# Stick-breaking values of eight heads as two 512-column blocks ahead of four pairs of heads, on one NeuronCore

## The chip, the cores and the metric

The kernel runs on one NeuronCore of one Trainium2 chip. The metric is the device time of one execution in microseconds (us), lower being better. The other seven cores of the chip take no part.

## What is computed

Two decoder layers over 256 positions of width 2048. The change lies in the second layer's stick-breaking attention, 16 heads of 128 columns each:

```python
u = h @ w_in_odd[o]                          # (256, 2048) @ (2048, 8192)
q, k, v, gate = jnp.split(u, 4, axis=-1)
...
z = jnp.einsum('bhtd,bhsd->bhts', qb, kb).astype(jnp.float32) * scale
mask = jnp.arange(t1)[None, :] < jnp.arange(t0, t1)[:, None]
log_beta = jax.nn.log_sigmoid(z)
log_keep = jnp.where(mask, jax.nn.log_sigmoid(-z), 0.0)
rev = jnp.cumsum(log_keep[..., ::-1], axis=-1)[..., ::-1] - log_keep
A = jnp.where(mask, jnp.exp(log_beta + rev), 0.0)
outs.append(jnp.einsum('bhts,bhsd->bhtd', A.astype(vb.dtype), vb))
...
x = x + (att * jax.nn.silu(gate)) @ w_out_odd[o]
```

Everything else of the two layers (pooling mixer, gated recurrence, cross-attention, norms) is the same before and after.

## The kernel before

Every projection is cut into chunks: 2048 rows of weight by 256 columns, one after the other, 136 of them (`C_KV0` = 0 to `C_END` = 136; the stick-breaking layer's input projection is chunks `C_SB` = 80 to 111). A chunk is cut into four pieces of four 128-row tiles. A piece passes through four engines:

- SP starts the transfer of the raw weights into `raw[:, p]`, once the piece of the chunk before has been converted (`lo_ready`).
- ACT writes the rounded high part (`split_hi`, L579), once the transfer has landed and PE has finished piece p of the chunk before (`piece_done`): `wpair` holds one chunk only.
- DVE writes the low part, raw minus high (`split_lo`, L842).
- PE multiplies (`piece`, L266 and L269): for each row tile two matmuls of 512 columns (high weights with high and low activations side by side) and two of 256 columns (low weights with high activations).

On ACT and DVE the work beside the conversions is hung into "slots": `slot(c, steps)` walks through the four pieces of chunk c while it converts chunk c+1, and runs a step after the conversion of the piece that the step names (`END`: before the conversion of the last piece, when the step waits for the whole chunk on PE). On PE the same is done by `hooks`. So the order of work on every engine is written out by hand, and every engine runs its own list strictly in order.

The stick-breaking layer is an engine loop of eight iterations, one for each pair of heads, with four chunks: queries, keys, values, gate. Within an iteration: `logits` (PE, L507 and L509, after piece 1 of the values chunk); `softplus` (a load of the activation table, L781, then Abs, Exp and Ln on ACT, L784 to L790, and two operations on DVE, L1218 and L1222); `cumulate` (DVE, scans L1229 and subtraction L1234, after piece 2); `weights` (Exp on ACT, L795, and a masked product on DVE, L1240, after piece 0 of the gate chunk); `turn` (six transposes on PE, L516, after piece 2 of the gate chunk); `turned` (copies on ACT, L800); `mix_values` (PE, L524 and L526, after piece 3); and the gate: `take` sums the two halves of the product in PSUM (L861), DVE scales (L1250), ACT takes the sigmoid (L804, with its own table load), DVE multiplies twice (L1255, L1258), ACT rounds (L806), DVE writes the low part into `ypair` (L1260), from which the output projection (`out_stage`, `C_OUT1`) multiplies.

The cross-attention's values (stage `kv`, just ahead of this stage) are computed in another form, `wide_piece` (L309): a block of 512 weight columns, 2048 rows deep, passes as two chunks of 1024 rows, and for each row tile there are six matmuls of 512 columns each, whose outputs are row-major. Two banks of PSUM hold one block.

At the entry of the stage PE waits for a count of evacuations (`evac_done` at 81) that only the first of the last two evacuations of the `kv` stage (L910, banks 2 and 3) brings up; the banks that it writes next, 0 and 1, were evacuated a block earlier.

Of the kernel before, what the change touches and what calls it, by code (L numbers as in the profile page):

```python
# [28 lines left out]
P = 128  # L29
# [42 lines left out]
def build(nc, x, mem, params, consts, inv_count, pool_w, w_in_even, w_out_even, w_in_odd, w_out_odd,  # L72
          xa_wq, xa_wkv, xa_wo, out, stop=None):
    with ExitStack() as ctx:
# [72 lines left out]
        sb_q, sb_k, sb_v, sb_sg = view(0, 2, S), view(512, 2, S), view(1024, 2, S), view(1536, 2, S)  # L147
# [24 lines left out]

        block = ctx.enter_context(nc.Block())
# [9 lines left out]
        def _(sp):  # L183
# [10 lines left out]
            def wide(c0, w):  # L194
                for e in range(4):
                    for half in range(2):
                        for p in range(NP):
                            c, k = c0 + 8 + 2 * e + half, 8 * half + 2 * p
                            sp.wait_ge(lo_ready, c * 4 + (p + 1))
                            sp.dma_start(raw[:, p].rearrange("p (a b) n -> p a (b n)", a=2),  # L200
                                         w[:, k:k + 2, D + e * 2 * CH:D + (e + 1) * 2 * CH]).then_inc(raw_in[p], 16)
# [21 lines left out]
            wide(C_KV0, W_kv[0])  # L223
# [14 lines left out]
            wide(C_KV1, W_kv[1])  # L238
# [15 lines left out]
        def _(pe):  # L254
# [37 lines left out]
            def kv(c0, first=0, ready=None):  # L292
                with pe.Fori(first, 4, 1) as it:
                    for j in range(2):
                        chunk(it * 2 + (c0 + j), j, ypair, "T", ready if j == 0 else None)
                for e in range(4):
                    for half in range(2):
                        for p in range(NP):
                            wide_piece(c0 + 8 + 2 * e + half, e, half, p)

            def wide_piece(c, e, half, p):
                if half == p == 0:
                    pe.wait_ge(evac_done, c + 1 if e == 0 else c)
                pe.wait_ge(lo_ready, c * 4 + (p + 5))
                for a in range(2):
                    k = 8 * half + 2 * p + a
                    for x_part, w_part in ((0, 0), (0, 1), (1, 0)):
                        for r in range(2):
                            last = mm(ps[:, 2 * (e % 2) + r, :].rearrange("p (b n) -> p b n", b=2),  # L309
                                      ypair[:, k, x_part, r * P:(r + 1) * P],  # L310
# [192 lines left out]
            with pe.Fori(0, 8, 1) as it:  # L503
                def logits():
                    pe.wait_ge(s["sb_kr"], it + 1)
                    for h in range(2):
# [3 lines left out]
                           start=False, stop=True, skip_group_check=True).then_inc(s["sb_z"], 1)  # L510

                def turn():
                    for h in range(2):
                        pe.wait_ge(s["sb_am"], it * 2 + (h + 1))
# [4 lines left out]
                def mix_values():  # L519
                    pe.wait_ge(s["sb_vr"], it + 1)  # L520
                    pe.wait_ge(s["sb_at"], it * 2 + 2)
                    for h in range(2):
                        v = slice(h * P, (h + 1) * P)
# [49 lines left out]
        def _(act):  # L573
# [205 lines left out]
            with act.Fori(0, 8, 1) as it:  # L779
                def softplus():  # L780
                    nc.scalar.preload_act_table_set("natural_log_exp_and_others")  # L781
                    for h in range(2):
                        act.wait_ge(s["sb_z"], it * 2 + (h + 1))
                        fn(sb_l[:, h, :], ps[:, 4 + h, 0:3 * P], ACT.Abs).then_inc(s["sb_abs"], 1)  # L784
                    for h in range(2):
                        act.wait_ge(s["sb_abs"], it * 2 + (h + 1))
                        fn(sb_l[:, h, :], sb_l[:, h, :], ACT.Exp, scale=-1.0).then_inc(s["sb_exp"], 1)
                    for h in range(2):
                        act.wait_ge(s["sb_exp"], it * 2 + (h + 1))
                        fn(sb_l[:, h, :], sb_l[:, h, :], ACT.Ln, bias=1.0).then_inc(s["sb_ln"], 1)  # L790

                def weights():
                    for h in range(2):
                        act.wait_ge(s["sb_log"], it * 2 + (h + 1))
                        fn(sb_a[:, h, :], sb_rc[:, h, :], ACT.Exp).then_inc(s["sb_aexp"], 1)  # L795

                def turned():
                    for h in range(2):
                        act.wait_ge(s["sb_tr"], it * 2 + (h + 1))
                        fn(sb_at[:, h, :], ps[:, 4 + h, 0:3 * P], ACT.Copy).then_inc(s["sb_at"], 1)  # L800

                def gate():
                    act.wait_ge(s["sb_gate"], it + 1)
                    fn(sb_sg, tmp[:, 1], ACT.Sigmoid).then_inc(s["sb_gsig"], 1)  # L804
                    act.wait_ge(s["sb_y"], it + 1)
                    fn(ypair[:, bass.ds(it * 2, 2), 0, :], tmp[:, 1], ACT.Copy).then_inc(s["y_hi"], 1)  # L806

                c = it * 4 + C_SB
                slot(c)
                slot(c + 1)  # L810
                slot(c + 2, ((1, softplus),))
                slot(c + 3, ((0, weights), (2, turned), (3, gate)))

            out_stage(C_OUT1)
# [20 lines left out]
        def _(dve):  # L835
# [368 lines left out]
            with dve.Fori(0, 8, 1) as it:  # L1204
                c = it * 4 + C_SB

                def queries():
                    take(c, 0, tmp[:, 0])
                    v.scalar_tensor_tensor(sb_q, tmp[:, 0], SB_SCALE, rs_row2, ALU.mult, ALU.mult).then_inc(s["sb_qr"], 1)

                def keys():
                    take(c + 1, 1, tmp[:, 1])
                    v.tensor_tensor(sb_k, tmp[:, 1], rs_row2, ALU.mult).then_inc(s["sb_kr"], 1)

                def softplus():
                    for h in range(2):
                        dve.wait_ge(s["sb_ln"], it * 2 + (h + 1))
                        v.scalar_tensor_tensor(sb_sp[:, h, :], ps[:, 4 + h, 0:3 * P], 0.0, sb_l[:, h, :],  # L1218
                                               ALU.max, ALU.add).then_inc(s["sb_sp0"], 1)
                    for h in range(2):  # L1220
                        dve.wait_ge(s["sb_sp0"], it * 2 + (h + 1))
                        v.tensor_tensor(sb_sp[:, h, :], sb_sp[:, h, :], const("sb_mask"), ALU.mult).then_inc(s["sb_sp1"], 1)  # L1222

                def cumulate():
                    for h in range(2):
                        dve.wait_ge(s["sb_sp1"], it * 2 + (h + 1))
# [5 lines left out]
                    for h in range(2):  # L1232
                        dve.wait_ge(s["sb_cum"], it * 2 + (h + 1))
# [3 lines left out]
                def weights():  # L1237
                    for h in range(2):
                        dve.wait_ge(s["sb_aexp"], it * 2 + (h + 1))
# [3 lines left out]
                def values():  # L1243
                    take(c + 2, 0, tmp[:, 0])
                    v.tensor_tensor(sb_v, tmp[:, 0], rs_col2, ALU.mult).then_inc(s["sb_vr"], 1)

                def gate():
                    t = tmp[:, 1]
                    take(c + 3, 1, t)
                    v.tensor_tensor(t, t, rs_row2, ALU.mult).then_inc(s["sb_gate"], 1)  # L1250

                def outputs():
                    t = tmp[:, 1]
                    dve.wait_ge(s["sb_gsig"], it + 1)
                    v.tensor_tensor(t, t, sb_sg, ALU.mult).then_inc(s["sb_gg"], 1)  # L1255
                    dve.wait_ge(s["sb_gg"], it + 1)
                    dve.wait_ge(s["sb_av"], it + 1)
                    v.tensor_tensor(t, ps[:, 6, :].rearrange("p (a b) -> p a b", a=2), t, ALU.mult).then_inc(s["sb_y"], 1)  # L1258
# [159 lines left out]
```

## Time and profile before

| | |
|---|---|
| time, median of 3 runs | 1649.04 us (1648.74 to 1649.05) |
| span of the profiled execution, first to last instruction | 1647.2 us |
| PE busy | 1633.7 us, 99% of the span |
| DVE busy | 1154.7 us, 70% |
| ACT busy | 796.1 us, 48% |
| stick-breaking stage on PE, first projection matmul to the first of the output projection | 958.25 to 1342.46, 384.2 us |

The profiled execution has no time beside its span; the runs' median lies 1.8 us above it, which is the part of an execution outside the first and last instruction. Busy means that an instruction of the engine is under way; in a view of time each row is one instruction or a merged group of like ones, with its start and duration, and in square brackets the idle time of that engine just ahead and what ended it.

### The profile page before, as it was taken

What the parts mean: (1) busy time and instruction counts of PE and PEld (TensorE: products, weight loads), DVE (VectorE), ACT (ScalarE), POOL (GpSimd) and SP (SyncE); (2) the same over time, 40 slices, a digit from 0 to 9 for tenths busy, and PEclk for the clock granted to TensorE, in tenths of its full rate; (3) what the DMA queues carried; (4) which work ended last, traced back from release to release, by engine and by line L of the source; (5) the groups of instructions that cost most, each with busy time, mean ns of one, the idle gap of its engine ahead of it and who ended that gap; (6) DMA issues with size and microseconds to landing.
All of it is one profiled execution on the core that took longest, in us unless ns stands there. A gap on an engine that the chain in (4) does not pass through costs nothing.

```text
span 1647.2 us, 25993 instructions
## 1 busy us (share of the span) xinstructions
PE 1633.7 (99%) x9492; PEld 1424.3 (86%) x9492; DVE 1154.7 (70%) x1269; ACT 796.1 (48%) x939; POOL 183.8 (11%) x126
## 2 busy tenths in 40 slices
PE   8999999999999999999999999999999999999998
PEld 7888888888888888988888888888888888888887
DVE  8855597777776777767765557767667777677664
ACT  6633434465554455445433345555555554455433
POOL 0000060000004310043100000000000003400043
PEclk9999999999999999999999999999999999999999
DMA  9666755555556554457666665556555556555363
GB/s 311 200 192 192 230 179 167 179 169 163 166 166 190 185 173 142 149 171 232 189 186 196 193 182 175 168 165 189 158 186 182 175 174 187 179 171 158 116 204 115
DMA packets 274680, 296.58 MB, mean 180 GB/s; under 512 B 9024, under 2 KB 255936, under 8 KB 274624
## 3 DMA queue, kind: packets, MB, share of 16 engines
q1 hardware_dynamic: 274480, 295.73, 58.3%
q8 instruction: 38, 0.62, 0.2%
q14 instruction: 18, 0.15, 0.0%
q10 hardware_dynamic: 144, 0.07, 0.0%
HBM read 293.68 MB, written 2.10 MB: 180 GB/s over the span
## 4 chain that ended last, share of the span: by engine, by line
PE 96%; DVE 2%; DMA 1%; ACT 1%; issue 1%; DVEq 0%; SPq 0%; ACTq 0%
PE ps L266 53%; PE ps L269 26%; PE ps L309 11%; PE ps L383 1%; PE ps L364 1%; DMA raw<-xa_wkv 1%; DVE wpair L842 1%; PE ps L509 0%; PE ps L524 0%; PE ps L423 0%; PE ps L516 0%; PE ps L374 0%; PE ps L446 0%; PE ps L478 0%; PE ps L473 0%
## 5 line engine op out<-in xcount | busy, mean ns | idle before, releaser
L842 DVE TENSOR_TENSOR wpair<-raw,wpair 128x1024 fp32r<-128x1024 f32 x544 | 700.8, 1301 | 306.0 <-ACT wpair L579 303.2
L579 ACT ACTIVATE wpair<-raw 128x1024 fp32r<-128x1024 f32 x544 | 574.5, 1059 | 698.1 <-PE ps L269 583.2
L266 PE MATMUL ps<-xpair,wpair 128*128 128x512 f32 x1920 | 607.6, 398 | 1.0 <-DVE xv L910 1.0
L266 PE MATMUL ps<-ypair,wpair 128*128 128x512 f32 x1528 | 481.1, 396 | 2.9 <-DVE wpair L842 2.9
L269 PEld LDWEIGHTS ps<-xpair,wpair 128*128 128x128 f32 x1920 | 361.0, 188 | 84.8
L269 PE MATMUL ps<-xpair,wpair 128*128 128x256 f32 x1920 | 378.1, 278 | 0.0
L269 PEld LDWEIGHTS ps<-ypair,wpair 128*128 128x128 f32 x1528 | 287.3, 188 | 67.5
L269 PE MATMUL ps<-ypair,wpair 128*128 128x256 f32 x1528 | 300.6, 278 | 0.0
L266 PEld LDWEIGHTS ps<-xpair,wpair 128*128 128x128 f32 x1920 | 293.1, 189 | 2.9 <-issue 2.0
L266 PEld LDWEIGHTS ps<-ypair,wpair 128*128 128x128 f32 x1528 | 232.6, 189 | 3.9 <-issue 3.2
L309 PE MATMUL ps<-wpair,ypair 128*128 128x512 f32 x768 | 174.5, 389 | 0.0
L309 PEld LDWEIGHTS ps<-wpair,ypair 128*128 128x128 f32 x768 | 144.1, 188 | 29.8
L1324 POOL TENSOR_TENSOR scratch<-xT,par 128x512 f32 (+1 forms) x24 | 42.3, 1764 | 825.1 <-DVE xT L996 825.1
L861 DVE TENSOR_REDUCE tmp<-ps 128x512 f32<-128x1024 f32 x88 | 107.5, 1222 | 31.2 <-PE ps L269 31.0
L266 PE MATMUL ps<-wpair,xpair 128*128 128x512 f32 x384 | 122.4, 400 | 0.0
L269 PEld LDWEIGHTS ps<-wpair,xpair 128*128 128x128 f32 x384 | 72.2, 188 | 17.0
L269 PE MATMUL ps<-wpair,xpair 128*128 128x256 f32 x384 | 75.6, 278 | 0.0
L266 PEld LDWEIGHTS ps<-wpair,xpair 128*128 128x128 f32 x384 | 59.1, 189 | 0.4
L1310 POOL TENSOR_TENSOR acc<-acc,sq 128x512 f32<-128x512 f32 x31 | 54.7, 1764 | 2.4
L1000 DVE TENSOR_TENSOR xpair<-scratch,xpair 128x512 f32 (+1 forms) x24 | 17.9, 745 | 42.3 <-ACT xpair L607 42.3
L607 ACT ACTIVATE xpair<-scratch 128x512 f32 (+1 forms) x24 | 15.2, 633 | 66.1 <-POOL scratch L1324 66.1
L994 DVE TENSOR_TENSOR xT<-ps,xT 128x512 f32 (+1 forms) x31 | 21.4, 690 | 24.7 <-PE ps L269 24.7
(186 smaller groups left out, 908.2 us busy)
## 6 DMA issues: line engine op xcount, KB each, us to landing
raw<-xa_wkv SPq DMA_DIRECT2D x128, 512.0 KB, 4.5
raw<-w_in_odd SPq DMA_DIRECT2D x128, 512.0 KB, 3.9
raw<-w_in_even SPq DMA_DIRECT2D x96, 512.0 KB, 3.7
raw<-xa_wq SPq DMA_DIRECT2D x64, 512.0 KB, 3.5
raw<-xa_wo SPq DMA_DIRECT2D x64, 512.0 KB, 3.6
raw<-w_out_even SPq DMA_DIRECT2D x32, 512.0 KB, 4.1
raw<-w_out_odd SPq DMA_DIRECT2D x32, 512.0 KB, 4.2
xkT<-mem SPq DMA_DIRECT2D x8, 512.0 KB, 6.8
```

What stands on the lines that cost most here:

```text
L266: mm(ps[:, 2 * parity + j, :], still[:, k, 0, j * P:(j + 1) * P], move[:, k].rearrange("p h n -> p (h n)"), start=(k == 0), stop=False)
L269: last = mm(ps[:, 2 * parity + j, S:2 * S], still[:, k, 1, j * P:(j + 1) * P], move[:, k, 0], start=False, stop=(k == KT - 1))
L309: last = mm(ps[:, 2 * (e % 2) + r, :].rearrange("p (b n) -> p b n", b=2), ypair[:, k, x_part, r * P:(r + 1) * P], wpair[:, KP * p + 2 * a: ...
L364: last = mm(ps[:, 4, r * S:(r + 1) * S], xq_qp[:, k, q_part, r * P:(r + 1) * P], ypair[:, bass.ds(h * 4 + k, 1), k_part, :].rearrange("p a ...
L383: last = mm(ps[:, 6 + b // 2, (b % 2) * S:(b % 2 + 1) * S], xq_v[:, m, v_part, b * P:(b + 1) * P], xq_pt[:, m, p_part, :], start=(m == 0 a ...
L579: fn(wpair[:, KP * p:KP * (p + 1), 0, :], raw[:, p], ACT.Copy).then_inc(hi_ready, 1)
L842: v.tensor_tensor(wpair[:, kp, 1, :], raw[:, p], wpair[:, kp, 0, :].bitcast(F32), ALU.subtract).then_inc(lo_ready, 1)
L861: v.tensor_reduce(dst, ps[:, 2 * parity:2 * parity + 2, :].rearrange("p j (h n) -> p j n h", h=2), AX.X, ALU.add).then_inc(evac_done, 1)
L994: v.tensor_tensor(xT[:, blk, :], both[:, :, 0], xT[:, blk, :], ALU.add).then_inc(s["x_half"], 1)
L1000: v.tensor_tensor(xpair[:, bass.ds(it * 4 + 2 * j, 2), 1, :], out_xg, xpair[:, bass.ds(it * 4 + 2 * j, 2), 0, :].bitcast(F32), ALU.subtrac ...
L1310: ins = g.tensor_tensor(acc[:], acc[:], sq[:], ALU.add)
L1324: g.tensor_tensor(dst, xT[:, blk, :], gb, ALU.mult).then_inc(s["xg_ready"], 1)
```

## The change

The values projection leaves the loop. For pairs 0 to 3, and again for pairs 4 to 7, a wide stage of four chunks comes first (two blocks of 512 columns, that is the values of eight heads), and then each pair has three chunks: queries, keys, gate. The stage still has 32 chunks. The values lie in a larger `sb_v`. The loop is written out for eight pairs on all engines.

The steps of a pair move as follows. `logits`, `softplus` and `cumulate` are now in the gate chunk, with the gate's `take` and scaling at its end, and its sigmoid on ACT behind the conversion of the last piece. `weights`, `turn`, `turned`, `mix_values` and the last products run in the next chunk: the next pair's queries (for pair 3 the first wide chunk, for pair 7 the first chunk of the output projection, where `turn` stands after piece 0 and `mix_values` after piece 1, and `weights` is pulled forward to the end of the gate chunk).

The core of the diff:

```diff
+        def sb_chunk(i, j):
+            return C_SB + 16 * (i // 4) + 4 + 3 * (i % 4) + j
...
-            with sp.Fori(0, 8, 1) as it:
-                for j in range(4):
-                    load_chunk(it * 4 + (C_SB + j), W_ino, it * CH + j * D)
+            for i in range(8):
+                if i % 4 == 0:
+                    wide(C_SB + 4 * i, W_ino, 2 * D + i * CH, blocks=2)
+                for j, base in enumerate((0, D, 3 * D)):
+                    load_chunk(sb_chunk(i, j), W_ino, base + i * CH)
...
-                c = it * 4 + C_SB
-                chunk(c, 0, xpair, "T", (xpair_ready, 16))
-                chunk(c + 1, 1, xpair, "T")
-                chunk(c + 2, 0, xpair, "N", hooks=((1, logits),))
-                chunk(c + 3, 1, xpair, "T", hooks=((2, turn), (3, mix_values)))
-
-            out_stage(C_OUT1, (ypair_ready, 32))
+            pe.wait_ge(xpair_ready, 24)
+            for i in range(8):
+                tail = sb_tail(i - 1, 2, 3) if i else ()
+                if i % 4 == 0:
+                    c = C_SB + 4 * i
+                    for e in range(2):
+                        for half in range(2):
+                            for p in range(NP):
+                                wide_piece(c + 2 * e + half, xpair, e, half, p, c + 1 if i and e == 0 else c + 2 * e)
+                                for at, work in tail:
+                                    if e == half == 0 and at == p:
+                                        work()
+                    tail = ()
+                chunk(sb_chunk(i, 0), sb_parity(i, 0), xpair, "T", hooks=tail, evacuated=0 if i % 4 == 0 else 1)
+                chunk(sb_chunk(i, 1), sb_parity(i, 1), xpair, "T")
+                chunk(sb_chunk(i, 2), sb_parity(i, 2), xpair, "T", hooks=((1, sb_logits(i)),))
+
+            out_stage(C_OUT1, (ypair_ready, 32), hooks=sb_tail(7, 0, 1))
...
-                slot(c + 2, ((1, softplus),))
-                slot(c + 3, ((0, weights), (2, turned), (3, gate)))
+            for i in range(8):
+                tail = ((0, sb_weights(i - 1)),) + sb_tail(i - 1, 2, 3) if i else ()
...
+                slot(sb_chunk(i, 0), tail)
+                slot(sb_chunk(i, 1))
+                slot(sb_chunk(i, 2), ((1, sb_softplus(i)),) + (((3, sb_weights(i)),) if i == 7 else ()) + ((3, sb_sigmoid(i)),))
...
-                slot(c, ((END, queries),))
-                slot(c + 1, ((END, keys),))
-                slot(c + 2, ((1, softplus), (2, cumulate), (END, values)))
-                slot(c + 3, ((0, weights), (END, gate), (3, outputs)))
+                slot(sb_chunk(i, 0), ((END, sb_queries(i)),) + tail)
+                slot(sb_chunk(i, 1), ((END, sb_keys(i)),))
+                slot(sb_chunk(i, 2), ((1, sb_softplus(i)), (2, sb_cumulate(i)), (END, sb_gate(i)))
+                     + (((3, sb_weights(i)),) if i == 7 else ()))
```

How the instructions stand, at three places. First PE at the entry of the stage: L309 before (L317 after) are the wide matmuls of the cross-attention's values from `ypair`, L266 and L269 (L274 and L277) those of a piece. Before:

```order
L309 MATMUL ps<-wpair,ypair 128x512 x384
L503 UNCONDITIONAL_BRANCH
L503 ISA
L260 ISA
L266 MATMUL ps<-xpair,wpair 128x512 x2
L269 MATMUL ps<-xpair,wpair 128x256 x2
```

and after:

```order
L317 MATMUL ps<-wpair,ypair 128x512 x384
L317 MATMUL ps<-wpair,xpair 128x512 x192
L274 MATMUL ps<-xpair,wpair 128x512 x2
L277 MATMUL ps<-xpair,wpair 128x256 x2
L274 MATMUL ps<-xpair,wpair 128x512 x2
```

The loop's entry is gone, and four chunks of wide matmuls (192) stand ahead of the first queries.

Second, ACT from the end of one pair's softplus on. Before, L790 is the Ln, L579 a conversion, L795 the Exp of `weights`, L800 the copies of `turned`, L804 the sigmoid (rows that only handle registers belong to the loop):

```order
L790 ACTIVATE scratch<-scratch 128x384 x2
L578 REGISTER_ALU
L579 ACTIVATE wpair<-raw 128x4x256
L578 REGISTER_ALU
L579 ACTIVATE wpair<-raw 128x4x256
L577 ISA
L578 ISA
L579 ACTIVATE wpair<-raw 128x4x256
L795 ACTIVATE scratch<-scratch 128x384 x2
...
L804 ACT_TABLE_LOAD
L804 ACTIVATE scratch<-tmp 128x512
```

and after (L812 the Ln, L601 a conversion, L825 the sigmoid, L819 the Exp of `weights`, L832 the copies, L836 the rounding of the output):

```order
L812 ACTIVATE scratch<-scratch 128x384 x2
L601 ACTIVATE wpair<-raw 128x4x256 x2
L825 ACT_TABLE_LOAD
L825 ACTIVATE scratch<-tmp 128x512
L601 ACTIVATE wpair<-raw 128x4x256
L819 ACT_TABLE_LOAD
L819 ACTIVATE scratch<-scratch 128x384 x2
L601 ACTIVATE wpair<-raw 128x4x256 x2
L832 ACTIVATE scratch<-ps 128x384 x2
L601 ACTIVATE wpair<-raw 128x4x256
L836 ACTIVATE ypair<-tmp 128x2x256
```

The sigmoid and its table load now stand between the conversion of the last piece and that of the next first piece, ahead of the Exp, and the Exp has a table load of its own.

Third, PE at the start of the output projection. Before, the last `mix_values` (L524, L526) stands ahead of the loop's end and the projection from `ypair` follows:

```order
L524 MATMUL ps<-scratch 128x256
L526 MATMUL ps<-scratch 128x128
L524 MATMUL ps<-scratch 128x256
L526 MATMUL ps<-scratch 128x128
L503 REGISTER_ALU
L503 COMPARE_AND_BRANCH
L266 MATMUL ps<-ypair,wpair 128x512 x2
L269 MATMUL ps<-ypair,wpair 128x256 x2
```

and after:

```order
L274 MATMUL ps<-ypair,wpair 128x512 x2
L277 MATMUL ps<-ypair,wpair 128x256 x2
L526 MATMUL ps<-cst,scratch 128x128 x6
L274 MATMUL ps<-ypair,wpair 128x512 x2
L277 MATMUL ps<-ypair,wpair 128x256 x2
...
L534 MATMUL ps<-scratch 128x256
L536 MATMUL ps<-scratch 128x128
```

The last pair's transposes (L526 after) stand behind one piece of the projection (four row tiles) and its `mix_values` (L534, L536) behind two.

## Rows read from the trace of the kernel before

**Rows 1.** The page: busy time of the engines; the chain's shares.

```profile
PE 1633.7 (99%) x9492; PEld 1424.3 (86%) x9492; DVE 1154.7 (70%) x1269; ACT 796.1 (48%) x939; POOL 183.8 (11%) x126
...
PE 96%; DVE 2%; DMA 1%; ACT 1%; issue 1%; DVEq 0%; SPq 0%; ACTq 0%
```

**Rows 2.** Who waited for whom on PE, 956 to 1400: total, times, longest.

```profile
PE ps L266 <- DVE xv L910: 1.0, 1, 1.0
```

**Rows 3.** PE in order of time: the wide stage and one iteration (start, duration).

```profile
869.98 87.23 PE L309 MATMUL ps<-wpair,ypair 128*128 128x512 f32 x384
958.25 0.70 PE L266 MATMUL ps<-xpair,wpair 128*128 128x512 f32 x2 [1.04 <-DVE xv L910]
...
969.48 0.63 PE L266 MATMUL ps<-xpair,wpair 128*128 128x512 f32 x2
...
980.62 0.63 PE L266 MATMUL ps<-wpair,xpair 128*128 128x512 f32 x2
...
993.10 0.62 PE L266 MATMUL ps<-xpair,wpair 128*128 128x512 f32 x2
...
1001.46 0.93 PE L516 MATMUL ps<-cst,scratch 128*128 128x128 f32 x6
1002.15 0.71 PE L266 MATMUL ps<-xpair,wpair 128*128 128x512 f32 x2
...
1005.04 0.59 PE L524 MATMUL ps<-scratch 128*128 128x256 f32 x2
```

**Rows 4.** All transposes of the stage on PE (duration ns min/median/max).

```profile
L516 PE MATMUL ps<-cst,scratch x48: 271/273/329, 1001.5 to 1338.3; 128*128 128x128 f32 x48
```

**Rows 5.** DVE in order of time, same iteration.

```profile
995.73 1.00 DVE L1234 TENSOR_TENSOR scratch<-ps,scratch 128x384 f32<-128x384 f32 x2
996.64 1.22 DVE L861 TENSOR_REDUCE tmp<-ps 128x512 f32<-128x1024 f32 x1
997.89 0.69 DVE L1245 TENSOR_TENSOR scratch<-tmp,rs 128x512 f32<-128x512 f32 x1
998.50 2.35 DVE L842 TENSOR_TENSOR wpair<-raw,wpair 128x1024 fp32r<-128x1024 f32 x2
1000.77 1.02 DVE L1240 SCALAR_TENSOR_TENSOR scratch<-scratch,cst 128x384 f32<-128x384 f32 x2
...
1009.00 0.69 DVE L1258 TENSOR_TENSOR tmp<-ps,tmp 128x512 f32<-128x512 f32 x1
```

**Rows 6.** ACT in order of time, same iteration.

```profile
993.29 1.06 ACT L579 ACTIVATE wpair<-raw 128x1024 fp32r<-128x1024 f32 x1 [1.06 <-PE ps L269]
996.08 1.06 ACT L579 ACTIVATE wpair<-raw 128x1024 fp32r<-128x1024 f32 x1 [1.73 <-PE ps L269]
997.05 0.92 ACT L795 ACTIVATE scratch<-scratch 128x384 f32<-128x384 f32 x2
...
1005.24 1.06 ACT L579 ACTIVATE wpair<-raw 128x1024 fp32r<-128x1024 f32 x1 [1.76 <-PE ps L269]
1006.32 1.28 ACT L804 ACT_TABLE_LOAD   x1
1007.61 0.63 ACT L804 ACTIVATE scratch<-tmp 128x512 f32<-128x512 f32 x1
1009.82 0.63 ACT L806 ACTIVATE ypair<-tmp 128x512 f32 x1 [1.58 <-DVE tmp L1258]
```

**Rows 7.** DVE busy in three slots (keys, values, gate); columns as on the page.

```profile
969.48:980.62 11.14, 11.14 (x66) 9.72 (x65) 6.73 (x6) 4.25 (x4) 0.00 (x0) 1.00 0.64 190
980.62:993.10 12.48, 12.48 (x75) 10.97 (x74) 7.70 (x10) 7.93 (x11) 0.00 (x0) 1.00 0.58 174
993.10:1006.27 13.17, 13.17 (x81) 11.52 (x79) 11.96 (x16) 6.86 (x9) 0.00 (x0) 1.00 0.51 157
```

**Rows 8.** PE's first matmuls of the program (duration ns min/median/max).

```profile
L402 PE MATMUL ps<-sq x18: 379/598/796, 1.5 to 7.4; 128*128 128x256 f32 x18
```

**Rows 9.** The last stretch: length, busy time by engine, granted clock 0.80.

```profile
1640.00:1647.00 7.00, 1.01 (x10) 0.77 (x8) 2.15 (x4) 1.84 (x4) 0.00 (x0) 0.80 0.75 300
```

More of the change, by code:

```diff
@@ L500, in _, with sb_logits, work @@
             kv(C_KV1, first=1)
-            with pe.Fori(0, 8, 1) as it:
-                def logits():
-                    pe.wait_ge(s["sb_kr"], it + 1)
+            def sb_logits(i):
+                def work():
+                    pe.wait_ge(s["sb_kr"], i + 1)
                     for h in range(2):
@@ L808, in _, with output_hi @@
[L808 to L814 removed]
+                def output_hi():
+                    act.wait_ge(s["sb_y"], i + 1)
+                    fn(ypair[:, 2 * i:2 * i + 2, 0, :], tmp[:, sb_parity(i, 2)], ACT.Copy).then_inc(s["y_hi"], 1)
+                return ((turn_at, turned), (hi_at, output_hi))
@@ new lines, in _ @@
+            for i in range(8):
+                tail = ((0, sb_weights(i - 1)),) + sb_tail(i - 1, 2, 3) if i else ()
+                if i % 4 == 0:
+                    for t in range(4):
+                        slot(C_SB + 4 * i + t, tail if t == 0 else ())
+                    tail = ()
+                slot(sb_chunk(i, 0), tail)
+                slot(sb_chunk(i, 1))
+                slot(sb_chunk(i, 2), ((1, sb_softplus(i)),) + (((3, sb_weights(i)),) if i == 7 else ()) + ((3, sb_sigmoid(i)),))
@@ L1202, in _, with sb_values, work, sb_queries @@
             kv(C_KV1, first=1)
[L1204 to L1215, printed above, removed]
+            def sb_values(c, e, n):
+                def work():
+                    dve.wait_ge(piece_done, (c + 1) * 4 + 8)
+                    for r in range(2):
+                        last = v.tensor_scalar(sb_v[:, r, e * 512:(e + 1) * 512], ps[:, 2 * e + r, :], rs_col[:, r:r + 1], None, ALU.mult)
+                        last.then_inc(evac_done, 1)
+                    dve.wait_ge(evac_done, c + 4)
+                    v.nop().then_inc(s["sb_vr"], 1)
+                return work
+            def sb_queries(i):
+                def work():
+                    c, t = sb_chunk(i, 0), tmp[:, sb_parity(i, 0)]
+                    take(c, sb_parity(i, 0), t)
+                    v.scalar_tensor_tensor(sb_q, t, SB_SCALE, rs_row2, ALU.mult, ALU.mult).then_inc(s["sb_qr"], 1)
+                return work
+            def sb_keys(i):
+                def work():
+                    c, t = sb_chunk(i, 1), tmp[:, sb_parity(i, 1)]
+                    dve.wait_ge(ypair_ready, 32 + i)
+                    take(c, sb_parity(i, 1), t)
+                    v.tensor_tensor(sb_k, t, rs_row2, ALU.mult).then_inc(s["sb_kr"], 1)
+                return work
+            def sb_softplus(i):
+                def work():
                     for h in range(2):
-                        dve.wait_ge(s["sb_ln"], it * 2 + (h + 1))
+                        dve.wait_ge(s["sb_ln"], i * 2 + (h + 1))
                         v.scalar_tensor_tensor(sb_sp[:, h, :], ps[:, 4 + h, 0:3 * P], 0.0, sb_l[:, h, :],
@@ new lines, in sb_outputs @@
+                return work
+            for i in range(8):
+                tail = ((0, sb_weights(i - 1)), (3, sb_outputs(i - 1))) if i else ()
+                if i % 4 == 0:
+                    c = C_SB + 4 * i
+                    slot(c, tail)
+                    slot(c + 1, ((END, sb_values(c, 0, i)),))
+                    slot(c + 2)
+                    slot(c + 3, ((END, sb_values(c + 2, 1, i)),))
+                    tail = ()
+                slot(sb_chunk(i, 0), ((END, sb_queries(i)),) + tail)
+                slot(sb_chunk(i, 1), ((END, sb_keys(i)),))
+                slot(sb_chunk(i, 2), ((1, sb_softplus(i)), (2, sb_cumulate(i)), (END, sb_gate(i)))
+                     + (((3, sb_weights(i)),) if i == 7 else ()))
```

113 lines of the change are left out of this document (64 added, 49 removed).

## The prediction

> **What bounds the kernel now.** The page comes first [rows 1]: PE is busy for 1633.7 of 1647.2 us and the chain that ended last lies on PE for 96%. DVE has 70% and ACT 48%, so neither is the bound on average. The view of waits says whether PE stands still where the change works: between 956 and 1400 us it has one idle stretch, 1.0 us at the entry of the stick-breaking stage [rows 2]. PE's order of time shows the rest of the stage without a gap, the boundaries of the engine loop included. So the change can gain only by making PE's own work shorter or by removing that 1.0 us, and it loses whatever new time PE waits.
>
> The averages hide what matters: how close PE is to waiting. PE's rows give the clock of an iteration [rows 3]. Keys run from 969.48 to 980.62 (11.14 us, a piece 2.79), values to 993.10 with the logits inside, gate to 1006.27 with transposes and value products inside. The transposes begin at 1001.46, which is 993.10 plus three pieces (8.36): PE arrives just there by itself. What it needs then is the masked weights. DVE computes them from 1000.77 to 1001.79 [rows 5], a head in about 0.55, so the first head is ready at 1001.32, 0.14 us ahead of the transposes, and the second head at 1001.79, just as three transposes (0.35) have passed. All 48 transposes last 271 to 329 ns [rows 4], so PE never waits visibly. The reader is to see that this hand-over has no slack: each microsecond by which weights come later is a microsecond of PE.
>
> **The sum, part by part.**
>
> *Wide matmuls.* Before the stage 384 wide matmuls take 87.23 us with the last one's run-out [rows 3]; their starts are some 0.2267 us apart, so 48, which is one chunk's worth of columns, take 10.88. A chunk in pieces takes 11.14. Eight chunks change form: 8 x 0.26 = -2.1 us. The operand is `xpair` in place of `ypair`, of the same shape; the bounds are 0 (if nothing comes of it here) and -2.1, and I take -2.1 as the nearest row has the same instruction.
>
> *The entry.* PE waits 1.04 us because it counts an evacuation of banks that it does not write next. The first wide block waits for one count less, reached a block earlier. That is -1.0; if part of it is the loop's entry it goes too, as the loop goes. Bounds -0.8 and -1.04.
>
> *No loop.* The boundaries cost PE nothing [rows 2], so removing them gains nothing there. Longer code must be fetched; the 384 unrolled wide matmuls run without idle time [rows 3]. Zero. SP issues as many transfers of as many bytes, in the order of the chunks, each a whole chunk ahead; zero, as long as the conversions keep that distance (a piece is converted some 2.5 us after PE frees it: 0.2 of hand-over, 1.06 on ACT and 1.22 on DVE [rows 3, 5, 6]; PE comes back to it after 8.4, which leaves nearly 6).
>
> *The moved tail, pairs 0 to 6.* Set T = 0 where PE ends the chunk that carries the logits, 993.10 in the shown iteration. Until `take` and scaling at its end DVE does the same work as before, gate in place of values: the subtraction ends at 3.63, `take` runs from 3.54 to 4.76, the scaling from 4.79 to 5.48 [rows 5]. DVE is busy without a break there, so the gate is scaled at 5.48, although PE ended at 0. From here on the order differs. ACT converted the next chunk's first piece at 2.98 (996.08) and ran the Exp of `weights` at 3.95 [rows 6]. Now the sigmoid of the gate stands ahead of both, and ACT works strictly in its written order:
>
> - table load behind the conversion that ends at 1.25, done at 2.55: the row of L804 shows the load starting at once and not at the gate's arrival [rows 6];
> - sigmoid from 5.61 (0.13 for the hand-over, as from 1009.69 to 1009.82 [rows 5, 6]) to 6.24;
> - the conversion that stood at 2.98: to 7.30;
> - the Exp's own table load, 1.28: to 8.58;
> - Exp, 0.92 for two heads: the first done at 9.09, the second at 9.50.
>
> DVE converts the low part beside this and waits. Its weights are done at 9.65 and some 10.1. PE arrives at 8.36; with 0.14 for the hand-over the first head starts at 9.79, the second at about 10.2, and the six are done at 10.6. Before, they were done at 9.05 (1002.15). PE waits some 1.5 us a pair. Seven pairs: +10.5; for pair 3 three wide pieces take 8.2 and not 8.4, +0.2 more. Bounds: 1.0 (if waits outside a loop are handled a little faster at each of the five hand-overs) and 2.0 a pair, so +7 to +14.
>
> The rest of that slot follows without a new wait. `turned` copies after ACT's delayed conversions, and about 12.5 is ahead of PE's arrival at `mix_values` (10.6 + 2.8 = 13.4). The outputs follow the queries' `take` at 13.6 (1.2, scaling 0.7, a conversion 1.2, two products 1.4, rounding 0.8, low part 0.7) and end near 19.6, in the next chunk; its first conversion stands behind the rounding on ACT and comes some 1.5 us late out of its 6. The keys slot, with 6.7 us of DVE's work in 11.1 [rows 7], has room for that.
>
> *The last pair.* Here `weights` is pulled forward, but PE arrives after one piece: 2.79. The Exp is early (the subtraction ends at 3.63, so about 4.3). On DVE `take`, scaling and one conversion come first, up to about 6.6, then the weights: 7.1 and 7.6. With the hand-over and three transposes PE is done at 8.05 in place of 2.79 + 0.69 = 3.48: +4.6. Bounds 3.5 and 5.5. The outputs then are done near 16.2 (value products to 12.1, conversion of the next piece to 13.3, two products to 14.7, rounding to 15.5, low part); PE reaches the piece that reads them at 17.7, since a piece of the next chunk was put in between. 1.5 us are left there, so nothing is added.
>
> Sum: -2.1 - 1.0 + 10.7 + 4.6 = +12.2. From the profiled execution's 1647.2 that is 1659.4, and with the 1.8 us by which the median of the runs lies above that span, 1661.2; I say **1661 us**. The bounds together give 7 + 3.5 - 3.1 = +7.4 (1656) with the smallest stalls and all of the gains, and 14 + 5.5 - 0.8 = +18.7 (1668) with the largest stalls and the least gain.
>
> **Where the skill bears on it.** The profile's table loads take 1.28 us and the Activate behind L804's begins 0.01 after it [rows 6]. The Trainium skill, "ScalarE: Activation LUTs", section "What ACT_TABLE_LOAD costs", gives the same 1283 ns and adds about 1380 ns of drain for each switch. The row shows no such drain, so the sum goes by the row; by the page it would be, as an estimate, 7 x 1.38 = 9.7 us more, 1671.
>
> **The rivals.**
>
> *No stall: 1646 us.* If the Exp does not come late, only the gains are left: 1649.0 - 3.1 = 1645.9. It decides by one place: ACT must not stand behind the sigmoid, or `take` must end some 1.5 us sooner. For it speaks only that ACT has much idle time; against it that DVE's rows run without a break up to the gate, and that an engine here never passes a waiting instruction. Had ACT not to wait for the gate, the Exp would be done near 7 and the weights, bound by DVE as now, in time.
>
> *Only the last pair stalls: 1650.5.* If the seven hand-overs lie inside the margins of reading (a slack of 1.5 us that the rows do not show), -3.1 + 4.6 = +1.5. Against it: the 0.14 us above.
>
> *The clock falls at the last pair: 1664.* PE stands idle for about 4.5 us there. In the last stretch of the program PE is idle behind its last matmul and the granted clock's mean is 0.80 [rows 9], so it fell from 2.4 to 1.2 GHz in that rest. At the program's start 18 matmuls of 128x256 take 598 ns in the median and 379 at best [rows 8]; if as many matmuls behind the stall ran so, they would cost up to 18 x 0.22 = 3.9, and I take +3. The Trainium skill, "TensorE: Matmul & The Clock Gate", section "Why this matters for your kernels", warns of idle gaps between bursts of matmuls for this reason; no row here shows a rest of just this length.
>
> *A switch of tables costs more than its row, or DVE becomes the bound: 1670.* If each of the seven new loads ahead of the Exp held ACT for a second 1.28 us, PE would wait 7 x 1.28 = 9.0 longer. The row of L804, with nothing between load and Activate, speaks against it. (It is the rule of the Trainium skill's page on ScalarE named above.) DVE alone could do the same: keys, values and gate slots hold 26.4 us of its work in 36.8 now [rows 7], and after the change three slots hold both heavy ones. With 2 us more of waiting on ACT it still fits, which speaks against it; if it did not, each pair would lose a conversion's 1.22, 8.5 in all.
>
> **Chances.** Both stalls as worked out: 0.78, with a range of its own of 1656 to 1666. Clock falls: 0.06. Drain or DVE: 0.04. Only the last pair: 0.05. No stall: 0.07, half of it just under and half just above 1645.7. A change of 0.2% (3.3 us) is about what a measurement of this kernel can tell from none; so faster 0.04, same 0.08 (1645.7 to 1652.3), slower 0.88. The range 1653 to 1666 leaves out the two light cases, the heaviest one and a little of the main one.
>
> **What would show it.** In the profile after: the wide matmuls on `xpair` 0.227 us apart; no wait at the stage's entry; PE waiting at the transposes for DVE's weights, seven times 1.5 us and once about 4.6; ACT's sigmoid starting only as DVE's scaling ends, and a table load between the following conversion and the Exp. Wrong would be: transposes without idle time ahead of them, then my chain on ACT has a step too long; waits at conversions (low part to matmul), then DVE is the bound; or a stretch of clock below 1.0 behind the last pair's transposes.

## The result, and the profile after

| | before | after |
|---|---|---|
| time, median | 1648.92 us (1648.74 to 1649.05, 4 runs) | 1662.14 us (1661.33 to 1662.82, 4 runs) |
| after over before | | 1.0079 (95% interval 1.0068 to 1.0091) |
| span of the profiled execution | 1647.2 us | 1659.5 us |

The change makes the kernel 13.2 us slower; 1661 was forecast. The profiled execution after took 1661.33 us, the least of the four, and the terms below are measured against it.

The page of the changed kernel, first engine busy times, then the chain's shares, then the wide matmuls on `xpair`, which answer to [rows 1]:

```profile
PE 1634.5 (98%) x9364; PEld 1418.7 (85%) x9364; DVE 1148.0 (69%) x1261; ACT 793.3 (48%) x938; POOL 183.8 (11%) x126
...
PE 92%; DVE 3%; ACT 2%; issue 1%; DMA 1%; DVEq 0%; SPq 0%; ACTq 0%
...
L317 PE MATMUL ps<-wpair,xpair 128*128 128x512 f32 x384 | 88.0, 390 | 0.0
```

PE's busy time has hardly moved, ACT's and DVE's have fallen by 3 and 7 us, and the span is 12.3 us longer. The averages say nothing of where. The chain does: ACT and DVE together have gone from 3% to 5%. The view of waits on PE, 900 to 1420, has one row (total, times, longest), where before stood [rows 2]:

```profile
PE ps L526 <- DVE scratch L1294: 12.3, 8, 4.3
```

The wait at the entry is gone; eight waits of the transposes (L526) for the masked weights (L1294) have come, the longest 4.3 us. PE's order of time shows the first pair's and the last pair's (start, duration; in brackets the idle time ahead):

```profile
1035.06 0.63 PE L274 MATMUL ps<-xpair,wpair 128*128 128x512 f32 x2
...
1044.71 1.02 PE L526 MATMUL ps<-cst,scratch 128*128 128x128 f32 x6 [1.13 <-DVE scratch L1294]
1045.48 0.71 PE L274 MATMUL ps<-xpair,wpair 128*128 128x512 f32 x2
...
1346.54 0.63 PE L274 MATMUL ps<-ypair,wpair 128*128 128x512 f32 x2
...
1353.74 1.54 PE L526 MATMUL ps<-cst,scratch 128*128 128x128 f32 x6 [4.26 <-DVE scratch L1294]
1354.94 1.20 PE L274 MATMUL ps<-ypair,wpair 128*128 128x512 f32 x2
...
1358.59 0.60 PE L534 MATMUL ps<-scratch 128*128 128x256 f32 x2
```

1035.06 is T of the prediction: the gate chunk ends and the next begins. The transposes begin at T + 9.65, where PE would have come to them at T + 8.36, and take 0.77 us until the next piece and not 0.69 [rows 3]. At the last pair they take 1.20, and the piece behind them, up to the value products (L534), 3.65 in place of 2.89: more on that below.

What ended last ahead of the first pair's transposes is read from the chain of waits in that stretch:

```profile
1040.85 0.33 issue
1041.19 1.04 ACT wpair L601
1042.25 1.28 ACT L819
1043.54 0.53 ACT scratch L819
1044.10 0.57 DVE scratch L1294
1044.71 1.02 PE ps L526 x6
```

A conversion, a table load, one head's Exp, its product on DVE, the transposes: the chain leaves PE and passes along ACT. The row ahead of it on ACT, in its order of time, says why the conversion runs only at 1041.19, though its piece was free on PE at about 1037.9 (T + 2.8):

```profile
1035.32 1.07 ACT L601 ACTIVATE wpair<-raw 128x1024 fp32r<-128x1024 f32 x1 [1.06 <-PE ps L277]
1036.41 1.28 ACT L825 ACT_TABLE_LOAD   x1
1040.65 0.63 ACT L825 ACTIVATE scratch<-tmp 128x512 f32<-128x512 f32 x1 [2.96 <-DVE tmp L1302]
```

ACT stands for 2.96 us ahead of the sigmoid, waiting for the gate's scaling on DVE (L1302). Before, the conversion came at T + 2.98 and the Exp at T + 3.95 [rows 6].

### The profile page after: what moved, and what is told of

Same layout as the page of the kernel before. It is cut to its first block, busy times and chain, and to the rows that moved or that the text cites. A ratio compares the mean times of both kernels' runs of the same rounds, so it can differ in the third digit from the quotient of the medians.

```text
span 1659.5 us, 24804 instructions
## 1 busy us (share of the span) xinstructions
PE 1634.5 (98%) x9364; PEld 1418.7 (85%) x9364; DVE 1148.0 (69%) x1261; ACT 793.3 (48%) x938; POOL 183.8 (11%) x126
## 4 chain that ended last, share of the span: by engine, by line
PE 92%; DVE 3%; ACT 2%; issue 1%; DMA 1%; DVEq 0%; SPq 0%; ACTq 0%
PE ps L274 47%; PE ps L277 23%; PE ps L317 15%; PE ps L391 1%; PE ps L372 1%; DVE wpair L877 1%; ACT wpair L601 1%; ACT L819 1%; PE ps L526 1%; PE ps L534 0%; PE ps L431 0%; DMA xkT<-mem 0%; DVE tmp L896 0%; DMA raw<-xa_wkv 0%; PE ps L517 0%
## 5 line engine op out<-in xcount | busy, mean ns | idle before, releaser
L877 DVE TENSOR_TENSOR wpair<-raw,wpair 128x1024 fp32r<-128x1024 f32 x544 | 702.5, 1301 | 327.0 <-ACT wpair L601 323.7
L601 ACT ACTIVATE wpair<-raw 128x1024 fp32r<-128x1024 f32 x544 | 573.8, 1058 | 675.1 <-PE ps L277 514.6
L274 PE MATMUL ps<-xpair,wpair 128*128 128x512 f32 x1920 | 608.4, 398 | 0.0
L274 PE MATMUL ps<-ypair,wpair 128*128 128x512 f32 x1528 | 481.5, 396 | 3.1 <-DVE wpair L877 3.1
L277 PEld LDWEIGHTS ps<-xpair,wpair 128*128 128x128 f32 x1920 | 360.6, 188 | 85.3
L277 PE MATMUL ps<-xpair,wpair 128*128 128x256 f32 x1920 | 377.8, 278 | 0.0
L277 PEld LDWEIGHTS ps<-ypair,wpair 128*128 128x128 f32 x1528 | 287.3, 188 | 68.0
L277 PE MATMUL ps<-ypair,wpair 128*128 128x256 f32 x1528 | 300.5, 278 | 0.0
L274 PEld LDWEIGHTS ps<-xpair,wpair 128*128 128x128 f32 x1920 | 293.7, 189 | 2.0 <-issue 0.6
L274 PEld LDWEIGHTS ps<-ypair,wpair 128*128 128x128 f32 x1528 | 233.1, 189 | 4.0 <-issue 3.3
L317 PE MATMUL ps<-wpair,ypair 128*128 128x512 f32 x768 | 174.5, 389 | 0.0
L317 PEld LDWEIGHTS ps<-wpair,ypair 128*128 128x128 f32 x768 | 144.0, 188 | 29.8
L896 DVE TENSOR_REDUCE tmp<-ps 128x512 f32<-128x1024 f32 x80 | 97.8, 1222 | 22.9 <-PE ps L277 22.7
L317 PE MATMUL ps<-wpair,xpair 128*128 128x512 f32 x384 | 88.0, 390 | 0.0
L317 PEld LDWEIGHTS ps<-wpair,xpair 128*128 128x128 f32 x384 | 71.9, 188 | 14.9
L274 PE MATMUL ps<-wpair,xpair 128*128 128x512 f32 x128 | 40.4, 397 | 0.0
L1372 POOL TENSOR_TENSOR sq<-xT 128x512 f32 (+1 forms) x31 | 33.1, 1068 | 0.0
```

The source lines that it names most:

```text
L274: mm(ps[:, 2 * parity + j, :], still[:, k, 0, j * P:(j + 1) * P], move[:, k].rearrange("p h n -> p (h n)"), start=(k == 0), stop=False)
L277: last = mm(ps[:, 2 * parity + j, S:2 * S], still[:, k, 1, j * P:(j + 1) * P], move[:, k, 0], start=False, stop=(k == KT - 1))
L601: fn(wpair[:, KP * p:KP * (p + 1), 0, :], raw[:, p], ACT.Copy).then_inc(hi_ready, 1)
L877: v.tensor_tensor(wpair[:, kp, 1, :], raw[:, p], wpair[:, kp, 0, :].bitcast(F32), ALU.subtract).then_inc(lo_ready, 1)
L896: v.tensor_reduce(dst, ps[:, 2 * parity:2 * parity + 2, :].rearrange("p j (h n) -> p j n h", h=2), AX.X, ALU.add).then_inc(evac_done, 1)
L1372: g.tensor_tensor(sq[:], block_ap, block_ap, ALU.mult).then_inc(s["x_sq"], 1)
```

## The experiments

The theory is that of the prediction: ACT stands behind the sigmoid, so the weights come late to a hand-over without slack. The rivals are that DVE is late by itself, that the table load is all of it, and that the wide form or the longer code costs something. Each run is timed against the kernel before on the same chip.

**The sigmoid behind the Exp.** On ACT, pairs 0 to 6:

```diff
-                tail = ((0, sb_weights(i - 1)),) + sb_tail(i - 1, 2, 3) if i else ()
+                tail = ((0, sb_weights(i - 1)), (0, sb_sigmoid(i - 1))) + sb_tail(i - 1, 2, 3) if i else ()
...
-                slot(sb_chunk(i, 2), ((1, sb_softplus(i)),) + (((3, sb_weights(i)),) if i == 7 else ()) + ((3, sb_sigmoid(i)),))
+                slot(sb_chunk(i, 2), ((1, sb_softplus(i)),) + (((3, sb_weights(i)), (3, sb_sigmoid(i))) if i == 7 else ()))
```

> The changed kernel with one edit: for pairs 0 to 6 the sigmoid of the gate stands behind the Exp of the weights (next slot, piece 0) and not ahead of it. Theory (ACT stands behind the sigmoid's wait, so the weights come late): the Exp runs about 4.1 us after the gate chunk's end as in the kernel before, needs no table load of its own, and the seven waits of 1.1 to 1.3 us at the transposes go; the last pair's wait of 4.3 us stays. 1661.3 - 9.8 = about 1651.5 us. Rival (DVE, which now has the gate's sum and scaling ahead of the weights, is late by itself): the seven waits stay, 1661 to 1662 us.

Measured: 1653.01 us, ratio to before 1.0025 (1.0015 to 1.0035), 9.1 us less than the changed kernel. PE's waits in the stage, and ACT in order of time at the first pair:

```profile
PE ps L526 <- DVE scratch L1294: 4.3, 1, 4.3
```

```profile
1038.07 1.06 ACT L601 ACTIVATE wpair<-raw 128x1024 fp32r<-128x1024 f32 x1 [1.72 <-PE ps L277]
1039.03 0.92 ACT L819 ACTIVATE scratch<-scratch 128x384 f32<-128x384 f32 x2
1039.97 1.28 ACT L825 ACT_TABLE_LOAD   x1
```

The seven waits are gone by the order on ACT alone, with DVE's order untouched; the rival (DVE late by itself) falls. The Exp follows the conversion directly, without a load, as expected. The time is 1.5 above the 1651.5 expected: 0.8 of that is that 1661.3 was the fastest run of the changed kernel and not its median; most of the rest is that the transposes still take 0.75 to 0.78 us here and not 0.69, which the last experiment explains.

**No switch of tables.** The gate uses Exp in place of the sigmoid, which leaves the order as it is:

```diff
-                    fn(sb_sg, tmp[:, sb_parity(i, 2)], ACT.Sigmoid).then_inc(s["sb_gsig"], 1)
+                    fn(sb_sg, tmp[:, sb_parity(i, 2)], ACT.Exp).then_inc(s["sb_gsig"], 1)
```

> The changed kernel with Exp in place of Sigmoid for the gate (this changes what the gate computes), so that no table is switched in the stage; the order on all engines stays. Theory: of a pair's 1.4 us only a part is the second table load of 1.28. The Exp of the weights then starts near 7.2 us after the gate chunk's end, DVE is bound by the conversion that waits behind the sigmoid (to 8.4), the weights are done at 8.9 and 9.4, and PE waits some 0.6 to 0.8 us a pair. 1661.3 - 7 x 0.65 = about 1657 us. Rival (the table load is all of it): the seven waits go, about 1651.5. Rival (the load costs a drain as well): more than 9 us are gained, under 1652.

Measured: 1657.05 us (1656.77 to 1658.2), ratio 1.0049 (1.0032 to 1.0066). PE's waits in the stage, and DVE in order of time at the first pair:

```profile
PE ps L526 <- DVE scratch L1294: 7.4, 8, 4.3
```

```profile
1042.63 1.22 DVE L877 TENSOR_TENSOR wpair<-raw,wpair 128x1024 fp32r<-128x1024 f32 x1 [0.52 <-ACT wpair L601]
1043.78 1.02 DVE L1294 SCALAR_TENSOR_TENSOR scratch<-scratch,cst 128x384 f32<-128x384 f32 x2
```

Seven waits fall from 8.0 to 3.1 us together, but stay. With the load gone from ahead of the Exp, DVE is next to be late: its own conversion (L877) waits for ACT's, and the weights stand behind it. So in this order the load is 0.7 of each pair's 1.4 us, and standing behind the sigmoid's wait, through the conversion, is the rest. The rival with a drain falls as well.

**The loop written out, before.** The four loops of the kernel before become plain repetitions; nothing else:

```diff
-            with pe.Fori(0, 8, 1) as it:
+            def stick(it):
...
+            for i in range(8):
+                stick(i)
```

> The kernel before with its stick-breaking loop written out eight times on SP, PE, ACT and DVE, and nothing else changed. Theory (the loop's boundaries cost PE nothing and longer code is fetched in time): 1649 us, within 0.5. Rival (fetching the longer code holds PE up, and is part of the changed kernel's loss): several us slower. Rival (the loop costs registers and branches on the way of the hand-overs): up to 1 us faster.

Measured: 1649.11 us (1648.89 to 1649.77, 10 runs), ratio 1.0002 (0.9992 to 1.0011): nothing.

**The entry's wait.** The same, with one line more in the first iteration on PE:

```diff
-                chunk(c, 0, xpair, "T", (xpair_ready, 16))
+                chunk(c, 0, xpair, "T", (xpair_ready, 16), evacuated=0 if it == 0 else 1)
```

> The kernel before with the loop written out and, at the entry of the stage, PE's count of evacuations one lower (the wait for banks that it does not write next). Theory: the 1.04 us of idle time at the entry go, 1648 us. Rival (what stands there is the entry of the loop or the first conversion, not the evacuation): 1649, and with the loop written out any gain is seen in the run without this edit too.

Measured: 1647.96 us (1647.71 to 1648.38, 10 runs), 1.15 less than the loop written out alone, or 1.12 by the times of the kernel before beside each; the ranges of the two do not touch. PE's wait for the evacuation is no longer in its list.

**No slack before.** The kernel before, with a repeated mask on DVE ahead of each pair's weights:

```diff
                 def weights():
+                    v.tensor_tensor(sb_sp[:, 0, :], sb_sp[:, 0, :], const("sb_mask"), ALU.mult)
                     for h in range(2):
```

> The kernel before with one idle operation of 128x384 (0.55 us, a repeated mask) on DVE ahead of each pair's product of weights and mask. Theory (the hand-over of the weights to PE's transposes has no slack in the kernel before): eight times up to 0.55 us, 1652.5 to 1653.5. Rival (there is slack of half a microsecond or more): no change, 1649.

Measured: 1652.87 us (1652.78 to 1653.05, 10 runs), ratio 1.0024 (1.0014 to 1.0034): 4.0 us for eight operations, each of which takes 0.47 us of DVE. PE in order of time shows, for the first pair, the last two matmuls ahead of the transposes, first in the kernel before (the rows that follow it are in [rows 3]), then here with the transposes and the next piece:

```profile
1001.23 0.40 PE L269 MATMUL ps<-xpair,wpair 128*128 128x256 f32 x2
```

```profile
1001.11 0.40 PE L269 MATMUL ps<-xpair,wpair 128*128 128x256 f32 x2
1001.73 1.02 PE L516 MATMUL ps<-cst,scratch 128*128 128x128 f32 x6 [0.23 <-DVE scratch L1241]
1002.51 0.71 PE L266 MATMUL ps<-xpair,wpair 128*128 128x512 f32 x2
```

The transposes start 0.62 us behind the start of these matmuls, where 0.23 passed before (1001.23 to 1001.46), and take 0.78 until the next piece and not 0.69: 0.48 more in all. (The brackets show only 0.23 of it, because the row of a matmul runs on for some 0.16 us beyond the point where the next one can start.) What DVE does ahead of the weights, PE pays in full. The hand-over was as tight as read, or tighter.

**The last pair's rest, filled.** Nine matmuls of 128x256 on constants into an unused bank, ahead of the last pair's transposes:

```diff
                 def turn():
+                    for n in range(9 if i == 7 else 0):
+                        mm(ps[:, 7, 0:S], ident, cst[:, 0:S], start=True, stop=True, skip_group_check=True)
                     for h in range(2):
```

> The changed kernel with nine matmuls of 128x256 on constants (0.43 us each, 3.9 us, into an unused bank) ahead of the last pair's transposes, where PE waits 4.3 us. Theory (the granted clock falls in that wait and costs about 1.2 us behind it): the clock stays at 1.00 there, the transposes and the piece behind them take 0.77 and 2.9 us in place of 1.20 and 3.65, and the time falls by about 1.2, to 1660 us, with runs closer together than the 1661.3 to 1662.8 now. Rival (the longer transposes and piece are a restart of the pipeline, not the clock): no change, 1661 to 1663. If the fillers run past the weights' arrival, slower by what they overrun.

Measured: 1660.09 us (1660.07 to 1660.19, 4 runs). The stretches from 1350 to 1360 (length, busy time by engine, granted clock, DMA share, GB/s), first of the changed kernel, then with the fillers:

```profile
1350.00:1355.00 5.00, 1.26 (x7) 1.26 (x7) 4.97 (x7) 3.96 (x6) 0.00 (x0) 0.82 0.20 58
1355.00:1360.00 5.00, 5.00 (x27) 4.44 (x26) 0.35 (x2) 1.72 (x3) 0.00 (x0) 0.84 0.61 191
```

```profile
1350.00:1355.00 5.00, 4.63 (x24) 3.67 (x23) 4.97 (x7) 4.31 (x7) 0.00 (x0) 1.00 0.18 60
1355.00:1360.00 5.00, 5.00 (x31) 4.42 (x30) 1.54 (x3) 1.31 (x2) 0.00 (x0) 1.00 0.55 178
```

Behind the fillers PE's order of time shows:

```profile
1353.71 1.01 PE L528 MATMUL ps<-cst,scratch 128*128 128x128 f32 x6 [0.37 <-DVE scratch L1296]
1354.47 0.71 PE L274 MATMUL ps<-ypair,wpair 128*128 128x512 f32 x2
...
1357.36 0.59 PE L536 MATMUL ps<-scratch 128*128 128x256 f32 x2
```

The transposes and the piece behind them take 0.76 and 2.89 us, as expected, in place of 1.20 and 3.65. The rival (a restart of the pipeline) falls, since PE restarts behind the rests of 1.1 us at the other pairs too, and there the transposes take 0.77 at a granted clock of 1.00. With the rest filled the clock stays up, the time falls by 1.2 against the profiled run and 2.05 against the median, and the runs lie within 0.12 us where the changed kernel's lay in two groups, 1661.33 and 1661.54, 1662.74 and 1662.82. More work on PE made the kernel faster.

**The last pair's tail, moved.** DVE's last weights ahead of the gate's sum, PE's last transposes and products each one piece later, ACT's last sigmoid behind the copies:

```diff
-            out_stage(C_OUT1, (ypair_ready, 32), hooks=sb_tail(7, 0, 1))
+            out_stage(C_OUT1, (ypair_ready, 32), hooks=sb_tail(7, 1, 2))
...
-            out_stage(C_OUT1, steps=sb_tail(7, 0, 1))
+            turned7, output7 = sb_tail(7, 1, 1)
+            out_stage(C_OUT1, steps=(turned7, (1, sb_sigmoid(7)), output7))
...
-                slot(sb_chunk(i, 2), ((1, sb_softplus(i)), (2, sb_cumulate(i)), (END, sb_gate(i)))
-                     + (((3, sb_weights(i)),) if i == 7 else ()))
+                slot(sb_chunk(i, 2), ((1, sb_softplus(i)), (2, sb_cumulate(i)))
+                     + (((END, sb_weights(i)),) if i == 7 else ()) + ((END, sb_gate(i)),))
```

> The changed kernel with the last pair's tail alone rearranged: DVE computes the last weights ahead of the gate's sum, the transposes stand behind piece 1 of the output projection and the value products behind piece 2, and ACT's last sigmoid behind the copies. Theory: the weights are ready about 5.0 us after the gate chunk, PE arrives at 5.6, so the 4.3 us of wait go, and with them the fall of the clock (about 1.2): 1661.3 - 5.7 = about 1655.6 us; the piece that reads the last outputs is reached at 13.1, they are written at about 12.6. Rival (the outputs come too late for that piece): 1656 to 1659 with a wait on DVE's low part of ypair there.

Measured: 1655.51 us (1655.43 to 1655.69, 5 runs), ratio 1.004 (1.0026 to 1.0054). PE's waits in the stage are then the seven alone:

```profile
PE ps L526 <- DVE scratch L1295: 8.0, 7, 1.3
```

**Both.** The first experiment's edit and this one together.

> The changed kernel with both rearrangements: the sigmoid behind the Exp of the weights in all pairs, and the last pair's tail moved. Theory: no wait of PE is left in the stage and only the gains stay: 1649.0 - 2.1 (wide matmuls) - 1.0 (entry) = about 1645.9 us. Rival (part of the loss is in the wide form itself, its evacuations or its transfers): 1648 or more.

Measured: 1646.35 us (1646.1 to 1646.62, 10 runs), ratio 0.9985 (0.9975 to 0.9994). PE has no wait left in the stage, and the 15.8 us gained are the 9.1 and 6.6 of the two edits alone. All of the loss was the order of the tail; the wide form, its evacuations and transfers cost nothing that is seen.

**The weights early in every pair.** On top of it DVE takes all weights ahead of the gate's sum, and ACT their Exp behind the conversion of the last piece:

```diff
-                tail = ((0, sb_weights(i - 1)), (0, sb_sigmoid(i - 1))) + sb_tail(i - 1, 2, 3) if i else ()
+                tail = ((0, sb_sigmoid(i - 1)),) + sb_tail(i - 1, 2, 3) if i else ()
...
-                     + (((END, sb_weights(i)),) if i == 7 else ()) + ((END, sb_gate(i)),))
+                     + ((END, sb_weights(i)), (END, sb_gate(i))))
```

> The run with both rearrangements (1646.35 us), and in every pair DVE computes the weights ahead of the gate's sum and scaling, ACT their Exp behind the conversion of the last piece. Theory (the 0.07 us a pair by which the transposes are still longer than in the kernel before, and 0.27 for the pair ahead of the second wide stage, are what is left of the hand-over; the wide form itself gives its 2.1 us in full): the weights are ready about 5 us after the gate chunk, 3 us ahead of PE, and 0.7 us go: 1645.7 us, which is the kernel before less 2.1 and 1.0. Rival (the transposes are longer by themselves in this place): no change, 1646.3. Rival (DVE's wait for the Exp delays the gate and the conversions): above 1646.5 with waits of PE at a conversion.

Measured: 1645.07 us (1644.82 to 1645.44, 10 runs) against 1649.08, ratio 0.9976 (0.9966 to 0.9985): faster than both kernels, and 0.6 more than expected. All transposes of the stage (duration ns min/median/max), and the first pair's in PE's order of time:

```profile
L526 PE MATMUL ps<-cst,scratch x48: 271/272/273, 1044.0 to 1342.6; 128*128 128x128 f32 x48
```

```profile
1043.95 0.82 PE L526 MATMUL ps<-cst,scratch 128*128 128x128 f32 x6
1044.53 0.71 PE L274 MATMUL ps<-xpair,wpair 128*128 128x512 f32 x2
```

From the transposes' start to the next piece 0.58 us pass, where 0.69 passed in the kernel before [rows 3] and 0.76 in the run with both. So six transposes need 0.58, and the kernel before itself waited 0.11 us a pair for the second head, without an idle row. The 329 ns at the top of [rows 4] are its sign: in each six the second head's first transpose lasted 327 to 329 ns, where it lasts 272 or 273 here. Eight pairs make 0.9 us, and this run lies 0.8 below 1649.0 - 3.1.

## Why the prediction was right

The forecast was 1661 us and slower by 12.2; measured are 1662.14 and 13.2. The mechanism was the one forecast, but that the sum came so close is in part luck, as two of its terms were off by about 1 us in opposite directions. By its steps:

*Wide matmuls, -2.1.* PE's order of time shows the start and the end of the first wide stage:

```profile
956.78 1.07 PE L317 MATMUL ps<-wpair,xpair 128*128 128x512 f32 x4
...
1000.30 0.62 PE L274 MATMUL ps<-xpair,wpair 128*128 128x512 f32 x2
```

The four chunks take 43.52 us, 10.88 each, as forecast. The run with the weights early against the one with only the entry's edit gives 2.9 less, or 3.1 by the times of the kernel before beside each, of which 0.9 is the hidden wait; 2.0 to 2.2 are left.

*Entry, -1.0.* Measured alone: 1.15.

*No loop, 0.* Measured alone: 0.2, within the measurement's uncertainty.

*Pairs 0 to 6, +10.7.* Six pairs cost 1.37 each (15.42 us pass from the end of the logits to the transposes where 5.77 + 8.36 did, and the transposes take 0.08 longer), pair 3 costs 1.57: +9.8, 0.9 less than forecast. The steps on ACT came where they were put: sigmoid T + 5.59 (forecast 5.61), end of the conversion 7.17 (7.30), end of the load 8.47 (8.58), start of the transposes 9.65 (9.79). Most of the difference is the hand-over from DVE to PE, put at 0.14 and here 0.04: the 0.14 had been read in the kernel before, where the first head lay ready while PE was still at work, so most of it was no price of a hand-over. The steps were added up from rows of an order that had not run: what carried over is each step's duration and that an engine does not pass a waiting instruction.

*Last pair, +4.6.* This term was 1.1 too small, and the measured one lies above its upper bound of 5.5: PE's rest of 4.4 us is as forecast, but the transposes behind it take 1.20 in place of 0.69 and the next piece 3.65 in place of 2.89, +5.7 in all in the profiled run. The sum left the fall of the clock out and had it as a rival only.

The sum of the terms as measured is -2.1 - 1.0 + 9.8 + 5.7 = +12.4; the spans differ by 12.3. The two misses, -0.9 and +1.1, nearly cancel.

Of the rivals, that of the clock came true beside the forecast, at 1.2 us in the profiled run and 2 by the medians, not at 3 (it was given 0.06 as the outcome, since its time lies 3 above). The clock's mean falls to 0.82 and 0.84 in the stretch that holds most of the rest and in the one behind it, that is partly to 1.2 GHz, and stays at 1.00 where PE had filler work. The Trainium skill, "TensorE: Matmul & The Clock Gate", section "Why this matters for your kernels", warns of such gaps; this case's trace agrees. The waits of about 1.1 us at the other pairs left the clock at 1.00.

"No stall" and "only the last pair" fell by the waits on PE. A dearer switch of tables fell too: ACT's Exp starts at 1043.54, 0.01 behind the load that runs from 1042.25 for 1.28, and the load starts 0.02 behind the conversion ahead of it. The drain of about 1380 ns for a switch in the Trainium skill, "ScalarE: Activation LUTs", section "What ACT_TABLE_LOAD costs", does not show in this case; the measurement decides, and the load alone is the price here. That DVE becomes the bound did not happen: no wait of PE at a conversion came in the stage.

One step was read a little wrong without harm: "PE never waits visibly" before. It waited 0.11 us a pair inside a group of transposes.

## What to carry to other kernels

When work is reordered on an engine that runs strictly in order, write out the new list with each wait and ask what stands behind it: here one sigmoid with an early place and a late input held up a conversion, an Exp and with them the engine that bounds the kernel, while the engine itself was idle half of the time. A gain of 3 us from better matmuls and a shorter entry is lost or kept by such places; measure the slack of the hand-overs first, by an extra operation where the question is close. And a wait hides in a group of instructions that lasts a little longer than the same group elsewhere, not only in the rows of idle time.

## What the hardware showed beside this

Filling PE's one long rest (4.3 us) with nine idle matmuls made the kernel 2 us faster and its runs agree within 0.12 us, where without them the runs lay in two groups 1.3 us apart. The clock's fall behind the rest accounts for the profiled run's 1.2. That the two groups are two lengths of the same fall is borne out by a trace of another kernel: the run without a switch of tables has the same rest, and its profiled execution, 1658.2 us, is the one long run of its four (the others took 1656.77 to 1657.17). There the rest ends at 1349.24, and the stretch behind it reads:

```profile
1350.00:1355.00 5.00, 5.00 (x18) 4.32 (x17) 0.78 (x1) 0.98 (x2) 0.00 (x0) 0.50 0.68 209
```

The granted clock is 0.50 all through, that is 1.2 GHz, and the transposes and the piece behind them take 1.19 and 5.04 us, 1.4 more together than the 1.20 and 3.65 in the trace of the changed kernel. For the changed kernel's own two longer runs there is no trace.
